# Late weight loads: single units through nine slots, or two units per transfer through four slot pairs

**Profile.** The page is one execution under the profiler, slowest core; times in us unless marked ns, Lnnn a source line. Parts: engine busy times, 40 slices in busy tenths (PEclk is TensorE's granted clock), DMA queues, the critical chain, the costliest instruction groups (busy, mean ns, idle before and its releaser), DMA issues.

```text
span 1127.6 us, 11058 instructions; the slowest of 8 cores (1121.6 to 1127.6 us)
## 1 busy us (share of the span) xinstructions
PE 979.2 (87%) x4312; PEld 571.0 (51%) x4312; DVE 809.7 (72%) x848; ACT 597.9 (53%) x542; POOL 3.8 (0%) x15
## 2 busy tenths in 40 slices
PE   4649689999999677999999989999898889888987
PEld 1106367777777344565555545554354335444553
DVE  2456388898898858987888877796667566656673
ACT  2132345656556658866666666674445433544452
POOL 0000000000000000000000000000000000000000
PEclk9758699999999898989999999999998889888989
DMA  9999999999999979999999999999999999999994
GB/s 287 334 337 336 334 336 284 338 333 339 336 333 330 333 259 331 331 331 334 339 340 337 337 339 336 339 338 331 337 347 333 336 343 338 336 339 342 330 336 174
DMA packets 53280, 369.38 MB, mean 328 GB/s; under 512 B 5836, under 2 KB 7788, under 8 KB 9196
## 3 DMA queue, kind: packets, MB, share of 16 engines
q1 hardware_dynamic: 52940, 368.41, 97.1%
q10 hardware_dynamic: 288, 0.26, 0.1%
HBM read 368.12 MB, written 0.52 MB: 327 GB/s over the span
## 4 chain that ended last, share of the span: by engine, by line
DMA 26%; PE 21%; DVE 8%; ACT 5%; issue 2%; DVEq 0%; ACTq 0%
DMA raw<-w_ua 15%; PE ps L568 7%; PE ps L570 6%; PE ps L569 6%; DVE w_lo L1138 6%; ACT w_hi L840 4%; DMA raw<-w_gb 4%; DMA raw<-w_wo 2%; DMA raw<-w_ga 2%; DMA raw<-w_pa 2%; DMA raw<-w_dn 2%; PE ps L717 1%; PE ps L733 0%; ACT L960 0%; PE ps L736 0%
## 5 line engine op out<-in xcount | busy, mean ns | idle before, releaser
L1138 DVE TENSOR_TENSOR w_lo<-raw,w_hi 128x2048 fp32r<-128x2048 f32 (+1 forms) x209 | 467.9, 2248 | 133.8 <-ACT w_hi L840 133.2
L840 ACT ACTIVATE w_hi<-raw 128x2048 fp32r<-128x2048 f32 (+1 forms) x209 | 391.7, 1881 | 254.9 <-DMA raw<-w_ua 92.7
L569 PE MATMUL ps<-w_hi,h_hi 128*67 128x512 f32 (+2 forms) x704 | 286.6, 407 | 0.0
L570 PE MATMUL ps<-w_lo,h_hi 128*67 128x512 f32 (+2 forms) x704 | 286.5, 407 | 0.0
L568 PE MATMUL ps<-w_hi,h_hi 128*67 128x512 f32 (+1 forms) x480 | 199.1, 415 | 52.9 <-DVE w_lo L1138 52.5
L1152 DVE SCALAR_TENSOR_TENSOR acc<-raw,cact,acc 128x1024 f32<-128x1024 f32 x92 | 118.0, 1283 | 63.8 <-DMA raw<-ada_w 62.1
L570 PEld LDWEIGHTS ps<-w_lo,h_hi 128*67 128x67 f32 (+2 forms) x704 | 100.8, 143 | 70.4 <-issue 9.2
L569 PEld LDWEIGHTS ps<-w_hi,h_hi 128*67 128x67 f32 (+2 forms) x704 | 101.4, 144 | 61.7 <-issue 7.3
L568 PEld LDWEIGHTS ps<-w_hi,h_hi 128*67 128x67 f32 (+1 forms) x480 | 68.8, 143 | 115.6 <-DVE w_lo L1138 72.9
L568 PE MATMUL ps<-w_hi,h_lo 128*66 128x512 f32 (+1 forms) x224 | 92.6, 413 | 24.0 <-DVE w_lo L1138 24.0
L574 PE MATMUL ps<-h_hi,w_lo 128*128 128x512 f32 x256 | 104.4, 408 | 7.9 <-DVE h_lo L1131 4.8
(11 more groups left out here) (166 smaller groups left out, 775.9 us busy)
## 6 DMA issues: line engine op xcount, KB each, us to landing
raw<-ada_w SPq DMA_DIRECT2D x96, 1024.0 KB, 19.6
raw<-w_ua SPq DMA_DIRECT2D x44, 1024.0 KB, 19.7
raw<-w_ul SPq DMA_DIRECT2D x44, 1024.0 KB, 21.2
raw<-w_dn SPq DMA_DIRECT2D x43, 1024.0 KB, 18.8
raw<-w_x SPq DMA_DIRECT2D x16, 1024.0 KB, 18.2
raw<-w_gr SPq DMA_DIRECT2D x16, 1024.0 KB, 13.5
raw<-w_gb SPq DMA_DIRECT2D x16, 1024.0 KB, 19.8
raw<-w_ga SPq DMA_DIRECT2D x16, 1024.0 KB, 20.1
```

The costliest lines, as they stand in the source:

```text
L569: pe.matmul(out, a_hi, b_hi, start=False, stop=False)
L570: return pe.matmul(out, a_hi, b_lo, start=False, stop=stop)
L840: act.activation(hi, full, ACT.Copy).then_inc(hi_made, 1)
L1138: v.tensor_tensor(lo, full, hi.bitcast(F32), ALU.subtract).then_inc(lo_made, 1)
```

**Starting point.**

| | before |
|---|---|
| time, median of 3 | 1117.11 us |
| span of the profiled execution | 1127.6 us (all cores 1121.6 to 1127.6) |
| times to set beside that span | the timed runs of the same kernel took 1117.1 to 1119.26 us; the profiled one has no time of its own |
| TensorE busy | 979.2 us (87%) |
| VectorE busy | 809.7 us (72%) |
| ScalarE busy | 597.9 us (53%) |
| DMA | 369.38 MB in 53280 packets, 328 GB/s mean |
| chain that ended last | DMA 26%, TensorE 21%, VectorE 8%, ScalarE 5% |

**Reference program.**

```python
mod = silu(c) @ ada_w + ada_b                       # six shifts, scales and gates
h = rms_norm(x, norm_mix_g) * (1 + sc1) + sh1
x_rnn, g_rnn, x_pool, g_br = split(h @ w_in + b_in)
ya = rg_lru(causal_dwconv(x_rnn), ...) * gelu(g_rnn)
yb = multiscale_pool(x_pool, pool_w, pool_b, pool_scale)
gate_a, gate_b = split(sigmoid(g_br))
x = x + gt1 * ((gate_a * (ya @ proj_a) + gate_b * (yb @ proj_b)) @ w_out)
h = rms_norm(x, norm_ffn_g) * (1 + sc2) + sh2
u_act, u_lin = split(causal_dwconv(h @ w_up))
x = x + gt2 * ((silu(u_act) * u_lin) @ w_down)
return rms_norm(x, final_g)
```

**Modification.** From `gr 1` on, units k and k+1 of a chunk (k even) come in one transfer of 2 MB into two neighbouring slots; the weights lie in memory so that a row of the transfer is 16384 contiguous bytes. The pairs of slots are (5, 6), (0, 1), (2, 3), (7, 8), taken in turn; the pool unit `pw` has slot 4. A pair's load waits for the last users of both slots. Both of its units wait on the semaphore of the pair's first slot. The last two units of the last `dn` chunk still come singly, as do all `gr 0` units.

```diff
@@ -52,6 +52,8 @@
 G_SLOT = LATE_HI + 1
 ADA_SLOTS, X_SLOTS = (0, 1, 2, 3, 4, 5, 6), (7, 8, 9)
 EARLY_HI = (LATE_HI + 2, LATE_HI + 3)
+PAIRS = ((5, 6), (0, 1), (2, 3), (7, 8))
+POOL_W_SLOT = 4
 LATE_HI_ORDER = (LATE_HI, LATE_HI + 2, LATE_HI + 3, LATE_HI + 1)
 
 
@@ -149,6 +151,12 @@
     return s
 
 
+def single(key):
+
+    name, n, k = key
+    return key[:2] == ("gr", 0) or (name == "dn" and n == GROUPS - 1 and k >= 2) or name in ("ada", "x", "g", "pw")
+
+
 def slots():
 
 
@@ -158,7 +166,7 @@
     late_from = units.index(units_of(chunks()[1])[0])
     heads_from = units.index(("ada", EARLY, 0))
     raw, hi, loads, last = {}, {}, [0] * SLOTS, {}
-    turns = {"ada": 0, "x": 0, "late": 0, "hi": 0}
+    turns, pair = {"ada": 0, "x": 0, "late": 0, "hi": 0}, None
 
     def pick(ring, name):
         turns[name] += 1
@@ -167,17 +175,27 @@
     for u, key in enumerate(units):
         late = u >= late_from
         if u == late_from:
-            turns["late"], turns["hi"] = turns["ada"] % len(ADA_SLOTS), 0
-        if key[0] == "g":
+            turns["hi"] = 0
+        if late and key[0] != "pw":
+            if key[2] % 2 == 0:
+                pair = pick(PAIRS, "late")
+            slot = pair[key[2] % 2]
+        elif key[0] == "pw":
+            slot = POOL_W_SLOT
+        elif key[0] == "g":
             slot = G_SLOT
-        elif late:
-            slot = pick(range(LATE_HI), "late")
         elif key[0] == "ada":
             slot = pick(ADA_SLOTS if u >= heads_from else ADA_SLOTS + (G_SLOT,), "ada")
         else:
             slot = pick(X_SLOTS, "x")
-        loads[slot] += 1
-        raw[key] = slot, loads[slot], last.get(slot)
+        if single(key):
+            loads[slot] += 1
+            raw[key] = slot, slot, loads[slot], (last.get(slot),)
+        elif key[2] % 2 == 0:
+            loads[slot] += 1
+            raw[key] = slot, slot, loads[slot], (last.get(slot), last.get(pair[1]))
+        else:
+            raw[key] = slot, pair[0], loads[pair[0]], ()
         if key[0] == "g":
             hi[key] = slot, last.get(slot)
         last[slot] = key
@@ -216,17 +234,17 @@
         "ada": dram("ada_w", [len(BLOCKS), AQ, P, UNIT]),
         "x": dram("w_x", [HEADS, 2, P, UNIT]),
         "g": dram("w_lru", [HEADS, 1, P, UNIT // 2]),
-        "gr": dram("w_gr", [NQ, 4, P, UNIT]),
+        "gr": dram("w_gr", [NQ, 2, P, 2 * UNIT]),
...
-        "dn": dram("w_dn", [GROUPS, 4, P, UNIT]),
+        "dn": dram("w_dn", [GROUPS, 2, P, 2 * UNIT]),
     }
     out_t = dram("out_t", [P, NT, OWN], "ExternalOutput")
 
@@ -432,11 +450,11 @@
 
         def loaded(key, j=0):
 
-            return (last_half_in, 16) if j else (raw_in[raw_at[key][0]], 16 * raw_at[key][1])
+            return (last_half_in, 16) if j else (raw_in[raw_at[key][1]], 16 * raw_at[key][2])
 
         def split_of(key):
 
-            slot, n = raw_at[key][0], w_of[key[0]].shape[3]
+            slot, n = raw_at[key][0], min(w_of[key[0]].shape[3], UNIT)
             hi = w_hi[:, hi_at[key][0] - LATE_HI]
             return raw[:, slot, 0:n], hi[:, UNIT - n:] if key[0] == "g" else hi, w_lo[:, slot, 0:n]
 
@@ -446,7 +464,7 @@
 
         def halves(key):
 
-            n, parts = w_of[key[0]].shape[3], 2 if key == w_keys[-1] else 1
+            n, parts = min(w_of[key[0]].shape[3], UNIT), 2 if key == w_keys[-1] else 1
             return [slice(j * n // parts, (j + 1) * n // parts) for j in range(parts)]
 
         def chunk_end(chunk):
@@ -496,11 +514,19 @@
         @block.sync
         def _(sp):
             def load(key):
-                slot, _, before = raw_at[key]
-                if before:
-                    sp.wait_ge(*used(before))
-                for j, half in enumerate(halves(key)):
-                    sp.dma_start(raw[:, slot, half], w_of[key[0]][key[1], key[2], :, half]).then_inc(loaded(key, j)[0], 16)
+                slot, _, _, befores = raw_at[key]
+                name, n, k = key
+                for before in befores:
+                    if before:
+                        sp.wait_ge(*used(before))
+                if single(key):
+                    alone = w_of[name].shape[3] <= UNIT
+                    w = w_of[name][n, k] if alone else w_of[name][n, k // 2, :, k % 2 * UNIT:(k % 2 + 1) * UNIT]
+                    for j, half in enumerate(halves(key)):
+                        sp.dma_start(raw[:, slot, half], w[:, half]).then_inc(loaded(key, j)[0], 16)
+                elif k % 2 == 0:
+                    sp.dma_start(raw[:, slot:slot + 2].rearrange("p a n -> p (a n)"), w_of[name][n, k // 2]
+                                 ).then_inc(loaded(key)[0], 16)
 
             sp.dma_start(par[:], params).then_inc(params_in, 16)
             for q in range(NQ):
@@ -1549,6 +1575,12 @@
     return np.ascontiguousarray(w).reshape(n // width, k // (tiles * P), P, tiles * width)
 
 
+def in_pairs(w):
+
+    a, k, p, n = w.shape
+    return np.ascontiguousarray(w.reshape(a, k // 2, 2, p, n).transpose(0, 1, 3, 2, 4)).reshape(a, k // 2, p, 2 * n)
+
+
 def kernel(x, c, ada_w, ada_b, norm_mix_g, w_in, b_in, conv_w, conv_b, lru_wa, lru_ba, lru_wx, lru_bx, lru_lambda,
            pool_w, pool_b, pool_scale, proj_a, proj_b, w_out, norm_ffn_g, w_up, ffn_conv_w, ffn_conv_b, w_down, final_g):
     import concourse.bacc as bacc
@@ -1572,17 +1604,17 @@
...
-        "w_gr": blocks(w_in, slice(D, 2 * D), MC, QT),
+        "w_gr": in_pairs(blocks(w_in, slice(D, 2 * D), MC, QT)),
...
-        "w_dn": np.ascontiguousarray(down),
+        "w_dn": in_pairs(down),
...
```

More of the change, by code:

```diff
@@ L218, in build @@
         "g": dram("w_lru", [HEADS, 1, P, UNIT // 2]),
-        "gr": dram("w_gr", [NQ, 4, P, UNIT]),
-        "xp": dram("w_xp", [NQ // 2, 4, P, UNIT]),
+        "gr": dram("w_gr", [NQ, 2, P, 2 * UNIT]),
+        "xp": dram("w_xp", [NQ // 2, 2, P, 2 * UNIT]),
         "pw": dram("w_pool", [1, 1, P, UNIT]),
[L222 to L228, removed]
-        "dn": dram("w_dn", [GROUPS, 4, P, UNIT]),
+        "ga": dram("w_ga", [NQ, 2, P, 2 * UNIT]),
+        "gb": dram("w_gb", [NQ, 2, P, 2 * UNIT]),
+        "pa": dram("w_pa", [NQ, 2, P, 2 * UNIT]),
+        "pb": dram("w_pb", [NQ, 1, P, 2 * UNIT]),
+        "wo": dram("w_wo", [NQ, 2, P, 2 * UNIT]),
+        "ua": dram("w_ua", [GROUPS, 2, P, 2 * UNIT]),
+        "ul": dram("w_ul", [GROUPS, 2, P, 2 * UNIT]),
+        "dn": dram("w_dn", [GROUPS, 2, P, 2 * UNIT]),
     }
@@ L1574 @@
         "w_lru": np.ascontiguousarray(np.concatenate(heads, 2).reshape(HEADS, 1, P, UNIT // 2)),
-        "w_gr": blocks(w_in, slice(D, 2 * D), MC, QT),
-        "w_xp": blocks(w_in, slice(2 * D, gates_at), MC, QT),
+        "w_gr": in_pairs(blocks(w_in, slice(D, 2 * D), MC, QT)),
+        "w_xp": in_pairs(blocks(w_in, slice(2 * D, gates_at), MC, QT)),
         "w_pool": np.ascontiguousarray(pool_k.reshape(1, 1, P, UNIT)),
-        "w_ga": blocks(w_in, slice(gates_at, gates_at + D), MC, QT),
-        "w_gb": blocks(w_in, slice(gates_at + D, None), MC, QT),
-        "w_pa": blocks(np.asarray(proj_a)[0], slice(None), MC, QT),
-        "w_pb": blocks(np.asarray(proj_b)[0], slice(None), MC, QT),
-        "w_wo": blocks(np.asarray(w_out)[0], slice(None), MC, QT),
-        "w_ua": blocks(up, slice(0, D_FF), MC, QT),
-        "w_ul": blocks(up, slice(D_FF, None), MC, QT),
-        "w_dn": np.ascontiguousarray(down),
+        "w_ga": in_pairs(blocks(w_in, slice(gates_at, gates_at + D), MC, QT)),
+        "w_gb": in_pairs(blocks(w_in, slice(gates_at + D, None), MC, QT)),
+        "w_pa": in_pairs(blocks(np.asarray(proj_a)[0], slice(None), MC, QT)),
+        "w_pb": in_pairs(blocks(np.asarray(proj_b)[0], slice(None), MC, QT)),
+        "w_wo": in_pairs(blocks(np.asarray(w_out)[0], slice(None), MC, QT)),
+        "w_ua": in_pairs(blocks(up, slice(0, D_FF), MC, QT)),
+        "w_ul": in_pairs(blocks(up, slice(D_FF, None), MC, QT)),
+        "w_dn": in_pairs(down),
     }
```

**Effect.** The kernel needs nearly the same time, 0.32% more.

| | before | after |
|---|---|---|
| time, median of 6 runs each | 1118.7 us | 1122.72 us |
| ratio, with 95% interval | | 1.0032 (1.0021 to 1.0043) |
| span of the profiled execution | 1127.6 us | 1121.8 us |
| DMA packets | 53280 | 37296 |
| DMA share, GB/s, 380 to 420 us, mean of 8 cores | 0.912, 305 | 1.000, 341 |

The kernel became slower by 0.32%, some 3.6 us; the ratio leaves out one of the six runs of the changed kernel, 1172.97 us, in a slow state in which four of the cores had a mean granted clock of 0.79 to 0.80, the others 0.85 to 0.88. The two spans go the other way: the profiled execution of the kernel before has a span of 1127.6 us, where its timed runs took 1117.1 to 1119.45 us.

The account below looks back on a forecast made before the run. The prediction took the kernel to be bound by its transfers where the change acts. From 1117.1 us it took 1.5 us for a higher rate and 0.5 us net for pauses, giving 1115 us, range 1103 to 1123 us.

Parts of the forecast that it names:

- bound by its transfers: Where the change acts, from 420 us to the end of the loads, transfers set the time: DMA share 0.99, 340 GB/s.
- units can go early: At 390 to 420 us, where about 6.6 us are lost on core 2, four more units can be loaded early.
- The rate: From 420 to 1110 us, halving the number of rows gains 0 to 1% of 690 us, likeliest 0.2%, 1.5 us.
- what the cores share: Something common to the cores, not the engines, seems to hold transfers at 340 GB/s; core 3 reached 392 while others paused.
- The pauses: Around the gr loads, fewer pauses from early loading and new ones from late slot release nearly cancel: 0.5 us net gain.
- the head start: Four more units loaded early at 390 to 420 us; later slot waits take back about as much as this gives.
- The way named for the other side: From 430 to 530 us, coarser release empties the queue repeatedly, about 0.5 us for each of 16 pairs: 1124 us; slower 0.28.
- the pairs suffice in the last stage: In the last stage, with an engine lag of 8 us, four pairs of slots are enough to keep transfers going.

**Why the prediction was wrong.**

A gain of 2 us was forecast, and a loss of 3.6 us came.

The main cause of the slowdown: a pair's load waits until both of its slots have been used, and around 420 to 450 us, where TensorE gives them back late, the transfers run dry. The mean DMA share of these 30 us fell from 0.996 to 0.669, 9.8 us more idle; against that stand only the 3.5 us of the old pause at 380 to 420 us, which is gone. It is the loading by twos and not the ninth slot that was given up: with the same eight slots in the same order, each loaded alone, the kernel took 1.0010 of the time before (0.9988 to 1.0032); with the same slots in pairs and rows of 8192 bytes as before, on the same chip, 1.0062 (1.0039 to 1.0084). From 380 to 450 us a core is idle 3.6 us in the kernel before, 4.5 us with the eight single slots, 8.4 us with the pairs of short rows and 9.9 us in the changed kernel. And with nine single slots kept until the gates, and pairs only from there, the time was that of the kernel before (0.9994, 0.9963 to 1.0025).

Over all the pauses named here a core of the changed kernel is idle 14.2 us where it was 3.8 us, some 10.5 us more. Larger transfers give back part of it: 342.6 GB/s against 339 in the last stage of kernels traced on one chip, 1.0% of the some 670 us from 420 us to the last loads, about 7 us. That leaves 3.5 us; 3.6 us (0.32%) were measured. So close a fit is partly luck, as the rate of an unchanged stage differs by up to 1.4% from one trace to another.

- That the kernel is bound by its transfers was right. With pairs throughout, where the share fell, time was lost; with pairs only in the last third, where the share stays at 1.00, the kernel took 0.37% less than before (interval 0.16 to 0.57%).
- That units can go early where the old pause stood, at 390 to 420 us, was right: the mean share at 380 to 420 us rose from 0.912 to 1.000.
- The rate, put at 0.2% or 1.5 us: mis-sized on the low side, with the measured value at the upper end of the range of 0 to 1%. In the last stage it was 1.0% between kernels timed together (342.6 against 339.2 GB/s), and 0.3% on another chip (340.6 against 339.5). The argument was that what the cores share seems to hold them at 340 GB/s; a mean of 343 was reached.
- The pauses, which were to come out even, with 0.5 us in favour: this is the step that failed. It set the time from a unit's landing to its release at 14.5 us, taken from the median landing time of all sixteen `gr` loads, against 13.6 us that four pairs can bear, and held that the shortfall would only take back the head start. But a median over a stage hides its worst moment. With these figures a pair is held for about 26 us, where four pairs last 24.9 us. Around the end of the last recurrent head the engines held it far longer: the pair loaded at 394.07 us came free at 428.51 us, 34.4 us later, and the next ones took 38 and 41 us. In that stretch TensorE was busy for 0.28 us from 414 to 420 us and had a granted clock of 0.50, the lower of its two levels, from 420 to 426 us. In place of 0.5 us in favour, 10.5 us of idle time were added, 6.3 of them from 380 to 450 us.
- The way named for the other side, many small gaps of 0.5 us for a total of 1124 us, came near the measured time (1122.7 us), and its mechanism, the coarser release, was the right one. But on core 2 it was two large holes at 420 to 450 us, not sixteen small ones, and their cost was partly paid back by the rate.
- That the pairs suffice in the last stage was right from 750 us on. At 690 to 750 us, where the MLP begins, 2.6 us were lost. With the pair's two units loaded separately, each usable when it had landed, that fell to 0.4 us: there it is the landing by twos that costs.

What stays open: row length and transfer size were changed together throughout, so the runs don't say which of them raised the rate. The rate's gain itself is seen clearly on one chip only. There the kernel with pairs of short rows took 1.0062 (1.0039 to 1.0084), an interval that overlaps that of the changed kernel (1.0021 to 1.0043); so its worth rests on the GB/s and on the kernel with pairs in the last third, which has long rows as well as the pairs. On the second chip the changed kernel and the one with short rows, each unit usable on its own landing, took the same time (1.0039 and 1.0031). Pairs with the ninth slot back, or with a tenth, weren't tried.

**What to carry to other kernels.**

A larger transfer is paid for in buffer: it is issued when its last slot is free and of use when all of it has landed. Hold it against the longest time from a slot's load to its release anywhere in the stage, not against the median, and use the large transfers only in the stretches where the queue never runs short: here pairs throughout cost 0.32% and pairs in the last third alone won 0.37%.

**What the runs showed of the hardware.**

A rate of 337 to 339.5 GB/s per core at a DMA share of 1.00, with rows of 8192 bytes in 1 MB transfers, was not the limit: with rows of 16384 bytes in 2 MB transfers it was 341 to 343. The share tells only that packets were under way, and a share of 1.00 doesn't say that nothing can be gained; the GB/s beside it have to be compared too. They also differ between executions of the same code: the first stage, 30 to 360 us, which no change touched, moved 331.4 GB/s in one trace and 335.9 in another.

In the kernel before, core 3 took 392 GB/s in the 10 us in which core 2 moved 197 GB/s. By the Trainium skill, HBM Reference, Specifications (TRN2), two neighbouring cores share one memory domain of about 716 GB/s, some 358 for each when both stream, and one alone gets more; the trace agrees in direction, as the steady rate of all cores stays below 358 (343) and one core goes beyond it while another pauses (392). It is a single case: in the same 10 us core 1 moved 174 GB/s, and core 0, at a share of 0.94, took only 327.
